# Attention heads of a transformer kernel: values with the weights on the stationary side, output projection begun in the last head, first norm ahead of the modulation weights

## What was changed

Start: SyncE loads the tokens ahead of the ring; the first norm's statistics and its product with h are computed before the modulation blocks, so that behind these only shift and scale are left. Heads: the row's probabilities are divided by their sum on VectorE before the transpose; the values then use the head's 64 value columns as stationary side, two query tiles on the two halves of the array's columns, and come out feature-major, copied straight to `merged`. The phase `turn` is gone. The loops over heads are written out. In the last head, TensorE does products of the output projection that need only the gating and convolution rows (k = 4 to 7), then more of them around the sums and roots of the attention norm. The projection's order and its slots' release change accordingly (`mix1`). `attn_tok` is renamed `fed_store`.

```diff
+MIX_FIRST = DC // 2
+FREE_TILES, THEN_TILES, ENDED_TILES, NORM_TILE = (4, 1, 2), (6, 7), (0, 3), 5
...
-        phase("turn", layer=l, tokens=tokens, tiles=tiles, adds=dict(merge=4))
         norm("attn", 4, tokens, 1, False, l)
-        phase("down", layer=l, which="mix", tokens=tokens, n=U_OUT, src="merged", glu_end=0,
-              adds=dict(unit=U_OUT, out=4 * U_OUT, h=DC * halves))
+        phase("mix1", layer=l, which="mix", tokens=tokens, n=U_OUT, adds=dict(unit=U_OUT, out=4, h=DC * halves))
...
+            for at, src in ((0, xT), (LAT, ctxT)):
+                sp.dma_start(h[:, :, at:at + LAT], src.rearrange("(c p) t -> p c t", p=P)).then_inc(x_in, 16)
...
             def ada(ph):
+                first = PLAN[1]
+                norm_sums(first)
+                norm_roots(first, 0)
                 with pe.Fori(0, ph.blocks) as i:
                     for k in range(0, DC, 2):
                         ada_units(ph, 0, k, k, i)
@@ -743,8 +751,11 @@
             def norm(ph):
                 s = norm_spec(ph)
-                if ph.at.std:
-                    pe.wait_ge(norm_std, ph.at.std)
+                if ph == PLAN[1]:
+                    return
+                if ph.what == "attn":
+                    return attn_norm(ph)
...
-                    if not isinstance(p, int):
-                        pe.wait_ge(attn_done, p * tiles + (T0 - tiles + CREDIT))
+                    if p:
+                        pe.wait_ge(attn_done, p - 1 + (H0 + CREDIT))
                     rotate(0, head_rot)
...
                 def turned(i, t):
-                    pe.wait_ge(exp_done, i * tiles + (T0 + t + 1))
+                    pe.wait_ge(probs_scaled, i * tiles + (T0 + t + 1))
+                    if t:
+                        pe.wait_ge(probsT_ready, i * tiles + (T0 + t))
                     for k in range(0 if t < 2 else 2, 4):
                         m = pe.transpose(PS[:, 4, k * P:(k + 1) * P], probs[:, t % 2, k * P:(k + 1) * P],
                                          ident)
                     m.then_inc(probs_turned, 1)
-                def values(i, t, last):
-                    k0 = 0 if t < 2 else 2
-                    pe.wait_ge(probsT_ready, i * tiles + (T0 + t + 1))
-                    pe.wait_ge(attn_done, i * tiles + (T0 + t + CREDIT))
-                    if t == 0 and not last:
-                        pe.wait_ge(head_rotated, i + (H0 + 2))
+                def values(i, pair, last):
+                    k0 = 2 * pair
+                    pe.wait_ge(probsT_ready, i * tiles + (T0 + 2 * pair + 2))
+                    if pair == 0:
+                        pe.wait_ge(attn_done, i + (H0 + CREDIT))
+                        if not last:
+                            pe.wait_ge(head_rotated, i + (H0 + 2))
                     for k in range(k0, 4):
-                        m = pe.matmul(PS[:, 7, 0:VD], probsT[:, t % 2, k * P:(k + 1) * P],
-                                      hval[:, k, bass.ds(i * VD, VD)], start=k == k0, stop=k == 3)
+                        for e in range(2):
+                            m = pe.matmul(PS[64 * e:64 * e + 64, 7, pair * P:(pair + 1) * P],
+                                          hval[:, k, i * VD:(i + 1) * VD], probsT[:, e, k * P:(k + 1) * P],
+                                          start=k == k0, stop=k == 3)
                     m.then_inc(pv_ready, 1)
-                def iteration(i, last):
-                    fill = (lambda k: None) if last else (lambda k: ada_units(ph, 0, k, k, i))
+                def iteration(i):
+                    fill = lambda k: ada_units(ph, 0, k, k, i)
                     pe.wait_ge(head_rope, i + (H0 + 1))
                     scores(i, 0)
                     scores(i, 1)
-                    if not last:
-                        project(ph, i + 1, 0)
-                        project(ph, i + 1, 1)
+                    project(ph, i + 1, 0)
+                    project(ph, i + 1, 1)
                     if tiles == 2:
                         fill(0)
                     turned(i, 0)
-                    if not last:
-                        sums(i + 1)
+                    sums(i + 1)
                     fill(0 if tiles > 2 else 2)
-                    values(i, 0, last)
                     if tiles > 2:
                         scores(i, 2)
                         turned(i, 1)
                         scores(i, 3)
                         fill(2)
-                        values(i, 1, last)
+                        values(i, 0, False)
                         fill(4)
                         turned(i, 2)
+                        fill(6)
+                        turned(i, 3)
+                        spread_roots(i + 1)
                     else:
+                        turned(i, 1)
                         fill(4)
-                        turned(i, 1)
-                    fill(6)
-                    if not last:
+                        values(i, 0, False)
+                        fill(6)
                         spread_roots(i + 1)
+                    ada_turn(ph, 0, i)
                     if tiles > 2:
-                        values(i, 2, last)
+                        values(i, 1, False)
+                def last_iteration(i):
+                    attn, out = (PLAN[PLAN.index(ph) + e] for e in (1, 2))
+                    rows = [(k, m_) for m_ in FREE_TILES for k in range(MIX_FIRST, DC)]
+                    spots = 2 * tiles
+                    def beside(spot):
+                        for k, m_ in rows[len(rows) * spot // spots:len(rows) * (spot + 1) // spots]:
+                            m = mix1_row(out, k, m_)
+                            if (k, m_) == rows[0]:
+                                m.then_inc(weights_used, 1)
+                    pe.wait_ge(head_rope, i + (H0 + 1))
+                    scores(i, 0)
+                    scores(i, 1)
+                    pe.wait_ge(norm_scaled, attn.at.scaled)
+                    pe.wait_ge(ada_done, out.at.ada)
+                    norm_sums(attn, range(3))
+                    beside(0)
+                    beside(1)
+                    turned(i, 0)
+                    beside(2)
+                    if tiles > 2:
+                        scores(i, 2)
+                    turned(i, 1)
+                    if tiles > 2:
+                        scores(i, 3)
+                    beside(3)
+                    values(i, 0, True)
+                    if tiles > 2:
+                        beside(4)
+                        turned(i, 2)
+                        beside(5)
+                        beside(6)
                         turned(i, 3)
-                        if not last:
-                            ada_turn(ph, 0, i)
-                    values(i, tiles - 1, last)
-                    if tiles == 2 and not last:
-                        ada_turn(ph, 0, i)
-                with pe.Fori(0, HEADS - 1) as i:
-                    iteration(i, False)
-                iteration(HEADS - 1, True)
-            def turn(ph):
-                pe.wait_ge(attn_done, ph.at.headtile + CREDIT)
-                for c in range(4):
-                    for t in range(ph.tiles):
-                        m = pe.transpose(PS[:, c, t * P:(t + 1) * P], attn_tok[:, t, c * P:(c + 1) * P], ident)
-                    m.then_inc(attn_turned, 1)
+                        beside(7)
+                        values(i, 1, True)
+                for i in range(HEADS - 1):
+                    iteration(i)
+                last_iteration(HEADS - 1)
+            def mix1_row(ph, k, m_):
+                return pe.matmul(PS[:, out_bank(m_), 0:ph.tokens],
+                                 ring[:, unit_in(ph.at.unit, (k - MIX_FIRST) % DC), m_ * P:(m_ + 1) * P],
+                                 merged[:, k, 0:ph.tokens], start=k == MIX_FIRST, stop=True, skip_group_check=True)
+            def attn_norm(ph):
+                out = PLAN[PLAN.index(ph) + 1]
+                first = range(MIX_FIRST, DC)
+                for m_ in THEN_TILES:
+                    for k in first:
+                        mix1_row(out, k, m_)
+                norm_sums(ph, (3,))
+                for m_ in ENDED_TILES:
+                    for k in first:
+                        mix1_row(out, k, m_)
+                norm_roots(ph, 0)
+            def mix1(ph):
+                tiles = [m_ for m_ in range(DC) if m_ != NORM_TILE]
+                for k in range(2):
+                    pe.wait_ge(norm_scaled, ph.at.scaled - 4 + k + 1)
+                    for m_ in tiles:
+                        mix1_row(ph, k, m_)
+                pe.wait_ge(norm_scaled, ph.at.scaled)
+                for k in (*range(MIX_FIRST, DC), 0, 1):
+                    m = mix1_row(ph, k, NORM_TILE)
+                    if k != MIX_FIRST:
+                        m.then_inc(weights_used, 1)
+                for k in range(2, 4):
+                    for m_ in range(DC):
+                        m = mix1_row(ph, k, m_)
```

(134 more changed lines are left out.)

15 lines of the change are left out of this document (9 added, 6 removed).

## What the kernel has to compute

```python
# adaptive modulation, needed by every norm of the layer
mod_l = jnp.split((sc @ w_ada[l] + b_ada[l])[:, None, :], ADA_CHUNKS, axis=-1)
h = ffn_half_step(h, mod_l[0], mod_l[1], mod_l[2], ...)     # modulate(rms_norm(h), shift, scale) @ w_in ...
...
def softmax_attend(q, k, v):
    s = jnp.einsum('bqhd,bkhd->bhqk', q, k, preferred_element_type=jnp.float32) * (QK_HEAD_DIM ** -0.5)
    p = jax.nn.softmax(s, axis=-1).astype(v.dtype)
    return jnp.einsum('bhqk,bkhd->bqhd', p, v)
...
def merge_groups(attn, sg, cv, g_out, w_mix_out):
    y = jnp.concatenate([rms_norm(attn, g_out[:ATT_WIDTH]),
                         rms_norm(sg, g_out[ATT_WIDTH:ATT_WIDTH + SG_WIDTH]),
                         rms_norm(cv, g_out[ATT_WIDTH + SG_WIDTH:])], axis=-1)
    return y @ w_mix_out
```

## Baseline

| what | value |
|---|---|
| measured time | 3473.65 us, median of 3 |
| profiled execution | 3474.44 us, span 3472.8 us |
| TensorE matmul busy | 3346.0 us (96%) |
| VectorE, ScalarE busy | 1602.8 us (46%), 678.2 us (20%) |
| granted TensorE clock, mean | 0.984 |
| DMA | 422.76 MB, mean 122 GB/s |

### One profiled run, no edit

The page is one execution under the profiler, slowest core; times in us unless marked ns, Lnnn a source line. Parts: engine busy times, 40 slices in busy tenths (PEclk is TensorE's granted clock), DMA queues, the critical chain, the costliest instruction groups (busy, mean ns, idle before and its releaser), DMA issues.

```text
span 3472.8 us, 42447 instructions
## 1 busy us (share of the span) xinstructions
PE 3346.0 (96%) x15820; PEld 2526.8 (73%) x15820; DVE 1602.8 (46%) x3483; ACT 678.2 (20%) x1440; POOL 101.6 (3%) x194
## 2 busy tenths in 40 slices
PE   7999999989999999999999999999999999999999
PEld 4888855555888878888665888444468888456888
DVE  4887832332887864445343100155444554255100
ACT  2000021541000020000244100155410000255100
POOL 0000000000000000000000000000000000000000
PEclk9999999999999999999999999999999999999999
DMA  6554421542554422222355444322022222321443
GB/s 252 171 174 152 149 67 65 205 156 85 180 166 154 158 77 91 85 85 85 108 200 219 141 154 140 106 67 73 13 88 88 85 85 85 105 91 61 141 154 105
DMA packets 114647, 422.76 MB, mean 122 GB/s; under 512 B 12896, under 2 KB 16096, under 8 KB 112448
## 3 DMA queue, kind: packets, MB, share of 16 engines
q1 hardware_dynamic: 88128, 317.76, 26.8%
q0 software_dynamic: 24000, 99.76, 8.8%
q10 hardware_dynamic: 2368, 3.11, 0.3%
HBM read 419.26 MB, written 1.31 MB: 121 GB/s over the span
## 4 chain that ended last, share of the span: by engine, by line
PE 91%; ACT 3%; DVE 3%; issue 2%; DMA 1%; DVEq 0%; SPq 0%; ACTq 0%
PE PS L852 29%; PE PS L904 17%; PE PS L797 12%; PE PS L965 8%; PE PS L1219 6%; PE PS L1210 3%; PE PS L925 2%; PE PS L1055 2%; PE PS L780 1%; PE PS L696 1%; PE PS L1289 1%; PE PS L1137 1%; PE PS L1120 1%; PE PS L1300 1%; DMA ring<-stream 1%
## 5 line engine op out<-in xcount | busy, mean ns | idle before, releaser
L797 PE MATMUL PS<-xn,ring 128*128 128x256 f32 (+1 forms) x1664 | 427.6, 419 | 4.8 <-ACT xn L1483 4.6
L797 PEld LDWEIGHTS PS<-xn,ring 128*128 128x128 f32 x1664 | 319.7, 193 | 105.6 <-issue 65.5
L852 PE MATMUL PS<-xn,ring 128*128 128x256 f32 x1312 | 305.4, 387 | 7.6 <-ACT xn L1474 7.6
L852 PEld LDWEIGHTS PS<-xn,ring 128*128 128x128 f32 x1312 | 253.1, 194 | 53.6 <-issue 17.1
L965 PE MATMUL PS<-arena,ring 128*128 (+2 forms) x1120 | 273.7, 408 | 1.6 <-DVE arena L1908 1.6
L1219 PE MATMUL PS<-xn,arena 128*128 128x512 f32 (+1 forms) x640 | 263.9, 538 | 1.4 <-ACT arena L1676 1.4
L965 PEld LDWEIGHTS PS<-arena,ring 128*128 128x128 f32 x1120 | 215.3, 192 | 59.0 <-issue 33.3
L904 PE MATMUL PS<-xn,ring 128*128 128x256 f32 x752 | 223.9, 380 | 0.0
L904 PE MATMUL PS<-arena,ring 128*128 128x256 f32 x784 | 202.2, 381 | 0.6 <-issue 0.3
L904 PE MATMUL PS<-xn 128*128 128x256 f32 x752 | 193.1, 380 | 0.0
L1489 ACT ACTIVATE arena<-PS 128x256 f32<-128x256 f32 x82 | 31.4, 382 | 762.9 <-PE PS L852 762.9
(11 more groups left out here) (280 smaller groups left out, 4627.1 us busy)
## 6 DMA issues: line engine op xcount, KB each, us to landing
ring<-stream SPq DMA_DIRECT2D x604, 512.0 KB, 3.3
arena<-fed_w POOLq DMA_DIRECT2D x112, 512.0 KB, 3.6
arena<-pair_m POOLq DMA_DIRECT2D x8, 1536.0 KB, 7.0
arena<-pair_n POOLq DMA_DIRECT2D x8, 1024.0 KB, 5.1
mix<-gate_sums POOLq DMA_DIRECT2D x32, 256.0 KB, 4.4
mix<-head_w POOLq DMA_DIRECT2D x16, 320.0 KB, 3.4
mix<-na_bias POOLq DMA_DIRECT2D x8, 512.0 KB, 3.9
h<-xT ACTq DMA_DIRECT2D x1, 1024.0 KB, 20.4
```

Source lines behind the costliest of these rows:

```text
L797: m = pe.matmul(PS[:, bank, 0:tokens], ring[:, s, k * P:(k + 1) * P], xn[:, k, 0:tokens], start=k == 0, stop=k == DC - 1)
L852: m = pe.matmul(out, weights, moving, start=k == 0, stop=k == 3)
```

## Timing with the edit

The kernel now needs 1.4% less time.

The changed kernel takes 3423.32 us (median of 4 runs, 3419.14 to 3426.84), the kernel before 3473.34 us in 4 runs: ratio 0.9856, 95% interval 0.9839 to 0.9873, 50.0 us faster. The profiled execution took 3422.09 us with a span of 3420.3 us.

A forecast was written before the change was run, and what follows sets the result against it. TensorE was taken to bound the kernel; 22.5 us from the last heads, 7 from the heads before and 5 from the start sum to 34.5 us saved, so 3439 us, within 3425 to 3453 us, faster by 1.0%.

The forecast's parts named there:

- The last heads: Last head to output projection, both layers: gaps filled with projection work save about 12.5 us in layer 0, 10 in layer 1.
- The heads before the last: The 14 earlier head iterations of layers 0 and 1: 0.5 us saved in each, 7 us in all.
- The cheaper values: Value products in the heads before the last: about 1 us freed in each head.
- The rope product: Product behind the spread roots, heads of both layers: has less work to hide under; no separate size given.
- the chain projection, squares, roots, maxes, exponentials, copy: Heads before the last: this sequence, which already ends a 1.25 us wait of the values, stays.
- The start: Before the first up-projection product: all but about 1 of 10.8 us could go, fed weights cost about 5; saved 5 us.
- The fear that the division ahead of the transposes would lengthen the chain: Division and later copy-out add 3 us in 14 heads, 42 us, giving 3481 us; no chance stated.

## Looking back

### Why the prediction was right in direction and too small

**Main cause of the 50 us.** In the two last heads TensorE stood still or ran at 1.2 GHz while the attention norm and the turning of the values went on. From the last head's first scores to the end of the output projection, layer 0 fell from 82.28 to 64.57 us and layer 1 from 48.29 to 34.64: 31.4 us. With all projection products put back behind the norm the same stretches took 72.53 and 41.88 us. So 15.2 us are projection work moved into time that TensorE otherwise lost, and 16.2 us the rest of the rearrangement of these stretches. Windows of the two stretches (length, busy us by engine, granted clock, DMA share, GB/s): before, with these products put back, and after.

```profile
757.52:839.80 82.28, 74.03 (x230) 37.22 (x229) 12.87 (x32) 14.09 (x29) 0.00 (x0) 0.90 0.18 59
1880.17:1928.46 48.29, 41.04 (x187) 33.82 (x186) 7.47 (x20) 9.22 (x23) 0.00 (x0) 0.82 0.33 114
```

```profile
744.63:817.16 72.53, 66.11 (x215) 30.96 (x213) 14.87 (x35) 10.31 (x22) 0.00 (x0) 0.95 0.20 73
1856.78:1898.66 41.88, 36.41 (x176) 29.51 (x177) 8.39 (x21) 6.88 (x16) 0.00 (x0) 0.92 0.31 114
```

```profile
746.35:810.92 64.57, 63.73 (x214) 29.53 (x212) 14.85 (x35) 10.15 (x22) 0.00 (x0) 1.00 0.22 80
1847.12:1881.76 34.64, 34.06 (x177) 27.54 (x177) 8.39 (x21) 6.90 (x16) 0.00 (x0) 1.00 0.36 133
```

TensorE stood still for 15.5 us of the two stretches before, for 11.9 with the products put back and for 1.4 after; its busy time was 115.1, 102.5 and 97.8 us. So of the 15.2 us of the early products 10.5 are idle time filled, and 4.7 are the same instructions at a higher granted clock. Of the other 16.2 us, 3.6 are idle time and 12.6 busy time: 5.4 are the turns that are gone (3.46 and 1.97), 4.2 the values of the two last heads (3.99 to 1.75 and 3.08 to 1.09), and the rest is scores, sums and first projection products that ran at half clock less often. The parts of the 16.2 us are read from these traces and were not run one by one.

**The last heads were forecast at 22.5 us and gave 31.4: this step failed, by size.** The prediction counted 13 us and 8.5 us that would remain in these stretches beside the projection (12 and 7.5 of TensorE's work, 1 of waiting each). Measured: layer 0 takes 33.48 us up to the normed part with 56 of the projection's 128 records in it; at 0.432 us a record (31.09 us for the 72 behind) these are 24.2 us, so 9.3 us remain. In layer 1, 18.90 less 56 times 0.219 (15.74 for 72) leaves 6.7 us. That is 5.5 us less than counted, and 5.0 of it is work: 8.4 and 6.1 us busy instead of 12 and 7.5. The same instructions take far less at full clock and with nothing to wait for between them: in layer 0 the norm's spreading was 2.08 us before and is 1.05 now, and its sums were spread over 2.12 us by ScalarE's squares and now take 0.86 and 0.43. The other 3.4 us were not in the sum at all: the projection itself starts at full clock now, where the granted clock was 0.64 and 0.62 in its first 5 us before. Before, its 128 records took 56.90 and 29.79 us; at the full-clock rate they take 55.3 and 28.0. These two rows of before and after show the same eight records of spreading, the first behind idle time, the second behind projection work:

```profile
779.88 2.08 PE L780 MATMUL PS<-rstd,cst 128*128 128x128 f32 x8 [1.54 <-DVE rstd L1889]
```

```profile
777.93 1.05 PE L792 MATMUL PS<-rstd,cst 128*128 128x128 f32 x8
```

**The heads before the last were forecast at 7 us, half a microsecond each, and gave 11.2.** The cheaper values were priced at about 1 us a head; they freed 1.65 us in layer 0 and 1.02 in layer 1. For layer 1 the forecast was near (15.30 to 14.87 us a head, 3.0 us in all, forecast 3.5), and so was its reason. The rope product, the product with the spread roots by which VectorE finishes the next head's queries and keys, was said to have less work to hide under: TensorE now waits 0.32 us for it ahead of every head's scores but the first's.

```profile
1832.25 1.98 PE L1127 MATMUL PS<-arena 128*128 128x512 f32 x4 [0.32 <-DVE arena L2348]
```

In layer 0 a head fell from 21.3 to 19.85 us. Here the step that failed was the chain. The prediction held that the chain projection, squares, roots, maxes, exponentials, copy would stay as long as it was. It did not: before, VectorE divided and copied out the first values between the roots and the next maxima, and the change took both operations out of that place. Moving only that one maximum ahead of them in the kernel before shortened a head by 0.5 us: the values that wait for the chain then started 12.91 us behind the head's first scores instead of 13.45. In the kernel after it is 12.92, so this one exchange accounts for the whole gain in the chain. Writing out the loops alone gave 0.3 us a head in layer 0 and nothing in layer 1; how much of that is left when the chain is shorter was not run. The end of a head after, from the values that wait for the chain to the next scores:

```profile
638.26 1.09 PE L1149 MATMUL PS<-probsT,arena 128*64 128x128 f32 x16 [1.61 <-ACT probsT L1720]
639.29 1.06 PE L700 MATMUL PS<-ring,cond 128*32 128x512 f32 x8
...
641.92 1.95 PE L792 MATMUL PS<-arena,cst 128*128 128x128 f32 x16
643.71 0.96 PE L737 MATMUL PS<-cst,adarow 128*128 128x8 f32 x8
644.60 0.66 PE L1149 MATMUL PS<-probsT,arena 128*64 128x128 f32 x8
645.19 1.98 PE L1127 MATMUL PS<-arena 128*128 128x512 f32 x4
```

The three pieces of a head, before and after: the values that wait for the chain start 13.45 and 12.92 us behind the head's first scores; the spreading of the roots starts at 16.85 and 16.58 us, as one transpose moved ahead of it; the next scores start 4.44 and 3.27 us behind the spreading. The last piece, 1.2 us, is the values: one group behind the spreading, where two groups stood with a transpose and a 0.5 us wait for VectorE's copy-out between them. In layer 0 the rope product cost no wait: it ends 0.06 us ahead of the next scores (643.91 plus 1.22), so there is almost no room left there either.

The values themselves cost 1.09 + 0.66 us a head in layer 0 where four groups of 1.10, 1.11, 0.56 and 0.63 stood before. In the Trainium skill, "TensorEngine Tiling (Array Packing)", section "When to Use Tiling", this is the exchange of stationary and streaming side with two column tiles, for a streaming side of at most 64, with a tiling factor of two; the trace agrees with 3.40 against 1.75 us.

**The start was forecast at 5 us and gave 3.2.** The two parts of this step were that all but 1 us of the 10.8 us between the last modulation block and the first product could go, and that fed weights asked for during the ring's busiest time would push the block back by 5 us. The second part was right: with these four loads held back the first product started at 39.51 instead of 44.26 us. The first part was 1.9 us too large: even so, the product started 7.9 us earlier than before and not 9.8, as the last block was added at 38.27 instead of 36.62 and the product followed it by 1.2. With only the start put back as it was, the product began at 47.34 us, and the last heads with their projections took 64.58 and 34.63 us, the same as in the full change. The 3.2 us are the upper end: in two more traces with the old start the product began at 46.97 and 45.83 us. The Trainium skill, "DMA: Bandwidth & Descriptors", section "Queues, rings and completion order", has each DMA engine serve in turn the queues that have work; the 4.75 us that a second queue cost the ring agree with it.

**The part that the prediction left out altogether: code that the change does not touch.** From the first up-projection of layer 1's second feed-forward half to the end, the profiled execution after takes 5.8 us less than the one before. The instructions are the same. Windows over that part: before, after, and with all early products put back.

```profile
1933.82:3472.80 1538.98, 1484.06 (x6664) 1088.20 (x6664) 520.56 (x1342) 328.52 (x743) 31.53 (x59) 0.98 0.30 99
```

```profile
1887.12:3420.30 1533.18, 1477.79 (x6664) 1083.54 (x6664) 520.48 (x1342) 328.63 (x743) 31.55 (x59) 0.99 0.30 99
```

```profile
1904.03:3447.30 1543.27, 1487.74 (x6664) 1089.31 (x6664) 520.45 (x1342) 328.40 (x743) 31.53 (x59) 0.98 0.30 98
```

VectorE's and ScalarE's busy times agree to 0.3 us; TensorE's moves by 10 us with the same 6664 records. Eight profiled executions of this part took 1533.2, 1536.6, 1537.4, 1539.0, 1539.0, 1541.0, 1541.3 and 1543.3 us, among them the kernel before with one edit in its heads (1539.0) and with its loops written out (1541.3). The clock is granted at half speed behind some of its idle times in one execution and not in another. These are the same 16 records behind the same idle time, 237 us into this part, before and after; the granted clock was 0.73 in the first and 1.00 in the second:

```profile
2170.61 9.67 PE L1196 MATMUL PS<-xn,ring 128*128 128x512 f32 x16 [1.60 <-ACT xn L1483]
```

```profile
2123.83 7.11 PE L1275 MATMUL PS<-xn,ring 128*128 128x512 f32 x16 [1.60 <-ACT xn L1571]
```

The same kernel varies in this way too: the four executions of the changed kernel took 3419.14, 3422.09, 3424.54 and 3426.84 us with mean granted clocks of 0.991, 0.990, 0.989 and 0.988. The Trainium skill says in "TensorE: Matmul & The Clock Gate", section "What's actually happening", that the same kernel shows different numbers of slow matmuls from run to run; these four executions agree. Whether the change made this part faster on average, or the profiled execution was a lucky one, stays open: each variant has one profile. The stretches in front of this part gave 46.7 us together and the medians differ by 50.0, so for some 3.3 us of the gain no cause is shown. The gain was 15.5 us above the forecast of 34.5: 8.9 from the last heads and 4.2 from the other heads, less 1.8 at the start, 0.9 from small differences between these stretches, and these 3.3. The larger share of the miss is therefore the sizing of the last heads, and not the clock in unchanged code.

**The fear that the division ahead of the transposes would lengthen the chain** (to 3481 us) did not come true. In a layer 0 head the four scalings on VectorE, two of 0.49 and two of 0.35 us, lie beside projection and modulation work, and no wait of TensorE for scaled probabilities appears in the seven heads of either layer. It does where nothing stands beside them: with all early products put back, TensorE waited 0.66 us for them in the last head of layer 0 and 0.68 in that of layer 1.

### What to carry to other kernels

Count what remains after filling a gap by full-clock durations of the same instructions elsewhere in the trace, not by their durations inside the gap, and add the slow start of the phase behind the gap: here that was 8.9 us of 31.4. When a per-iteration chain crosses an in-order engine, look for operations in front of its links that feed something else; one exchange of lines gave 0.5 of the 1.4 us a head. And when work is moved earlier, ask which loads its completion releases: four loads that were issued at 18.5 us, and at 36.9 us when held back, cost 4.75 of the 7.9 us that the new start could give.

### What the runs showed of the hardware that was not expected

Unchanged code of 1540 us took up to 10 us more or less from one profiled execution to another, with TensorE's busy time moving along and its granted clock between 0.98 and 0.99. That is more than several of the effects studied here.

Nor does the length of an idle time alone tell whether the clock falls. In the profiled execution of the changed kernel, six of the seven layer 0 heads wait 1.61 us ahead of the values and run them in 1.09 us; one waits 1.97 us, runs them in 1.98 us at half clock, and takes 21.78 us instead of 19.85. But with the early products put back behind the norm the same head waited just as long and kept full clock, and so it did in two of the three other variants of the changed kernel. First the slow head of the changed kernel, then the same head with the products put back:

```profile
678.31 1.98 PE L1149 MATMUL PS<-probsT,arena 128*64 128x128 f32 x16 [1.97 <-ACT probsT L1720]
```

```profile
678.18 1.09 PE L1149 MATMUL PS<-probsT,arena 128*64 128x128 f32 x16 [1.96 <-ACT probsT L1716]
```

That head took 20.20 us at full clock in the three traces. In the four other executions with these loops the seven heads took 138.9 to 139.2 us instead of 140.8; so the wait of 1.97 instead of 1.61 us cost 0.4 us, and the half clock behind it another 1.6. What decides between the two clocks is not shown by these traces.
